# Causal masks of the SSD decay tiles: from products on TensorE to adds on VectorE

### Which function is being tuned?

```python
def segsum(a):
    T = a.shape[-1]
    cs = jnp.cumsum(a, axis=-1)
    diff = cs[..., :, None] - cs[..., None, :]
    mask = jnp.tril(jnp.ones((T, T), dtype=bool))
    return jnp.where(mask, diff, -jnp.inf)
...
    Lm = jnp.exp(segsum(a))
    y_diag = jnp.einsum("bclgn,bcsgn,bgjcls,bcsgjp->bclgjp", Cc, Bc, Lm, X)
...
    y_f, s_f = ssd_scan(xs, dt[:, :, 0], A[0], Bm, Cm, init_f.astype(jnp.float32))
    flip = lambda t: t[:, ::-1]
    y_b, s_b = ssd_scan(flip(xs), flip(dt[:, :, 1]), A[1], flip(Bm), flip(Cm), init_b.astype(jnp.float32))
    y = y_f + flip(y_b) + d_skip.astype(jnp.float32)[:, None] * xs
```

### Which lines change?

The two -1e30 tiles become plain float32 in SBUF, swapped in their source since the product with the identity transposed them, and the identity copy for that product goes. `seg` is left with its one product per bank. A new DVE step `mask(i)` adds the mask tile to both PSUM banks of tile `i` and writes the sum to SBUF. ACT then takes the exponentials in place in SBUF, and the PSUM banks come free after the mask step rather than after the exponentials. The even tiles rotate over three buffers (`EmF`; the third is `tmp`). In the scan loop DVE issues the masks of head `h+1` before it waits for the exponentials of head `h`.

```diff
--- before.py
+++ after.py
@@ -298,11 +298,12 @@
             o = t * P + (4 if t == NS else 0)
             return slice(o, o + P)
 
+        EmF = [Em[:, 0, :], Em[:, 2, :], tmp[:, :, :].rearrange("p a b -> p (a b)")[:, 0:TOK]]
+
         csT = [nc.alloc_sbuf_tensor_at("csT_a", [P, 3 * P], F32R, offset=cst_at + 4 * C_LE), nc.alloc_sbuf_tensor_at("csT_b", [P, 2 * P], F32R, offset=par_at)]
         hsel = nc.alloc_sbuf_tensor_at("hsel", [P, 64], F32R, offset=par_at + 8 * P)
-        ident_r = nc.alloc_sbuf_tensor_at("ident_r", [P, P], F32R, offset=cst_at + 4 * C_MEAN)
-        bar = [nc.alloc_sbuf_tensor_at("bar_f", [P, P], F32R, offset=cst_at + 4 * C_LT),
-               nc.alloc_sbuf_tensor_at("bar_b", [P, P], F32R, offset=cst_at + 4 * C_GT)]
+        bar = [nc.alloc_sbuf_tensor_at("bar_f", [P, P], F32, offset=cst_at + 4 * C_GT),
+               nc.alloc_sbuf_tensor_at("bar_b", [P, P], F32, offset=cst_at + 4 * C_LT)]
 
         ident = cst[:, C_ID:C_ID + P]
         m_le, m_ge = cst[:, C_LE:C_LE + P], cst[:, C_GE:C_GE + P]
@@ -340,7 +341,7 @@
             row_ready xin_ready ent_done up_copied gq_ready silu_ready hid_ready hidT_ready out_ready scattered
             dtr_mm dt_a dt_b dt_c da_ready cum_mm ex_ready cumT_mm csT_high csT_ready lead_ready bar_ready cproj_mm raw_ready cconv_ready xf_ready xtr_mm xs_a xs_v
             z_mm z_silu hT_high hT_low wx_high wx_low wz_high wz_low y_z rms_a rms_b ytr_mm yT_ready out_mm out_added 
-            seg_mm exp_m w_ready yd_mm yd_added xw_ready off_mm off_added st_mm prev_ready
+            seg_mm masked exp_m w_ready yd_mm yd_added xw_ready off_mm off_added st_mm prev_ready
             st_out y_stored""".split()
 
         s = {n: sem(n) for n in names}
@@ -1008,15 +1009,12 @@
                 def seg(i):
                     n = 16 * g + i
                     if n >= 2:
-                        pe.wait_ge(s["exp_m"], NT * (n - 1))
+                        pe.wait_ge(s["masked"], n - 1)
                     j = 32 * (i % 2) + HG * g + i // 2
                     pick = hsel[:, j:j + 1].broadcast_to([P, P])
-                    eye = ident_r[:, :].rearrange("p (a b) -> p a b", a=1)
                     for q in range(2):
                         out = bank[2 * q + n % 2][:, 0:(3 - q) * P]
-                        pe.matmul(out.rearrange("p (a b) -> p a b", b=P), bar[i % 2][:, :],
-                                  eye.broadcast_to([P, 3 - q, P]), start=True, stop=False)
-                        ins = pe.matmul(out, pick, csT[q][:, :], start=False, stop=True)
+                        ins = pe.matmul(out, pick, csT[q][:, :], start=True, stop=True)
                     ins.then_inc(s["seg_mm"], 1)
 
                 def ydiag(h):
@@ -1025,7 +1023,7 @@
                         pe.wait_ge(s["yd_added"], H - 1)
                     pe.wait_ge(s["w_ready"], H + 1)
                     for c in range(NT):
-                        ins = pe.matmul(bank[4 + h % 2][:, c * HD:(c + 1) * HD], Em[:, 2 * (h % 2), c * P:(c + 1) * P],
+                        ins = pe.matmul(bank[4 + h % 2][:, c * HD:(c + 1) * HD], EmF[h % 3][:, c * P:(c + 1) * P],
                                         xs[:, c, h * HD:(h + 1) * HD], start=True, stop=True)
                     ins.then_inc(s["yd_mm"], 1)
 
@@ -1034,7 +1032,6 @@
                 else:
                     ssd_turn(g, 3)
                     pe.wait_ge(s["raw_ready"], 6)
-                    pe.wait_ge(s["bar_ready"], 3)
                     seg(0)
                     seg(1)
                     ssd_turn(g, 4)
@@ -1509,9 +1506,8 @@
                     A(Ex[:, c, :], bank[(7, 7, 6, 6, 5)[c]][:, o:o + 192], ACT.Exp).then_inc(s["ex_ready"], 1)
                 A(csT[0][:, :], bank[4][:, 0:3 * P], ACT.Copy).then_inc(s["csT_high"], 1)
                 A(csT[1][:, :], bank[5][:, 192:192 + 2 * P], ACT.Copy).then_inc(s["csT_high"], 1)
-                A(ident_r[:, :], ident, ACT.Copy).then_inc(s["bar_ready"], 1)
-                A(bar[0][:, :], m_lt, ACT.Copy, scale=-1e30).then_inc(s["bar_ready"], 1)
-                A(bar[1][:, :], m_gt, ACT.Copy, scale=-1e30).then_inc(s["bar_ready"], 1)
+                A(bar[1][:, :], m_lt, ACT.Copy, scale=-1e30).then_inc(s["bar_ready"], 1)
+                A(bar[0][:, :], m_gt, ACT.Copy, scale=-1e30).then_inc(s["bar_ready"], 1)
 
             def ssd_scan(g):
 
@@ -1524,11 +1520,12 @@
                     H = HG * g + i // 2
                     if H >= 2:
                         act.wait_ge(s["yd_mm"], H - 1)
-                    act.wait_ge(s["seg_mm"], n + 1)
+                    act.wait_ge(s["masked"], n + 1)
                     j = 32 * (i % 2) + H
+                    em = Em[:, i % 4, :] if i % 2 else EmF[i // 2 % 3]
                     for c in range(NT):
-                        src = bank[2 * (c // 3) + n % 2][:, (c % 3) * P:(c % 3 + 1) * P]
-                        A(Em[:, i % 4, c * P:(c + 1) * P], src, ACT.Exp, bias=lead[:, c, j:j + 1]).then_inc(s["exp_m"], 1)
+                        out = em[:, c * P:(c + 1) * P]
+                        A(out, out, ACT.Exp, bias=lead[:, c, j:j + 1]).then_inc(s["exp_m"], 1)
                 if g == 0:
                     act.wait_ge(s["z_late"], 32)
                 for t in range(3):
@@ -2192,11 +2189,32 @@
                                            bank[4 + h % 2][:, 0:NT * HD].rearrange("p (t d) -> p t d", d=HD),
                                            ALU.mult, ALU.add).then_inc(s["yd_added"], 1)
 
+                def mask(i):
+
+                    n, h = 16 * g + i, i // 2
+                    dve.wait_ge(s["seg_mm"], n + 1)
+                    if h >= 3 and i % 2 == 0:
+                        dve.wait_ge(s["yd_mm"], HG * g + h - 2)
+                    if i == 0:
+                        dve.wait_ge(s["bar_ready"], 2)
+                    em = Em[:, i % 4, :] if i % 2 else EmF[h % 3]
+                    for q in range(2):
+                        m = 3 - q
+                        ins = V.tensor_tensor(em[:, 3 * P * q:3 * P * q + m * P].rearrange("p (a b) -> p a b", b=P),
+                                              bank[2 * q + i % 2][:, 0:m * P].rearrange("p (a b) -> p a b", b=P),
+                                              bar[i % 2][:, :].rearrange("p (a b) -> p a b", a=1).broadcast_to([P, m, P]),
+                                              ALU.add)
+                    ins.then_inc(s["masked"], 1)
+
                 dve.wait_ge(s["xs_a"], TURNS * (g + 1))
                 dve.wait_ge(s["xs_v"], TURNS * (g + 1))
                 if g:
                     dve.wait_ge(s["ytr_mm"], NT * g)
                     dve.wait_ge(s["rms_a"], g)
+                else:
+                    dve.wait_ge(s["z_stored"], 16 * (2 * NT - 2))
+                mask(0)
+                mask(1)
                 wz_rest(g, 0)
                 wz_rest(g, 1)
                 for h in range(HG):
@@ -2205,11 +2223,14 @@
                         wz_rest(g, 3)
                     if g == 0 and h in (2, 4):
                         x_final(XN_ORDER[3 + (h - 2) // 2])
+                    if h < HG - 1:
+                        mask(2 * h + 2)
+                        mask(2 * h + 3)
                     n = 16 * g + 2 * h
-                    a = 2 * (h % 2)
+                    w = EmF[h % 3]
                     dve.wait_ge(s["exp_m"], NT * (n + 2))
-                    link(V.tensor_tensor(Em[:, a, :], Em[:, a, :], Em[:, a + 1, :], ALU.add))
-                    V.tensor_tensor(Em[:, a, :], Em[:, a, :], CB, ALU.mult).then_inc(s["w_ready"], 1)
+                    link(V.tensor_tensor(w, w, Em[:, 2 * (h % 2) + 1, :], ALU.add))
+                    V.tensor_tensor(w, w, CB, ALU.mult).then_inc(s["w_ready"], 1)
                     if h >= 2:
                         y_evac(h - 2)
                 y_evac(HG - 2)
```

### What did one profiled run look like?

How to read it: one execution, slowest core, us unless ns; L and a number is a source line. 1 busy time by engine, 2 the same in 40 slices (tenths; PEclk the granted TensorE clock), 3 DMA queues, 4 the chain that set the end, 5 groups by cost and what they waited for, 6 DMA issues and landing times.

```text
span 2153.3 us, 37388 instructions
## 1 busy us (share of the span) xinstructions
PE 2001.8 (93%) x16084; PEld 1246.8 (58%) x16084; DVE 1317.1 (61%) x2394; ACT 480.2 (22%) x1101; POOL 213.4 (10%) x176
## 2 busy tenths in 40 slices
PE   8999689999999999988999999999979999999994
PEld 5554367355555334478697797786743555653433
DVE  1999986455446445367785684776954544554534
ACT  3121254100000000155354245235330000000002
POOL 1000003200000000100201101111050000000000
PEclk9999799999999999979999999999989999999997
DMA  8366705899999999922024123231289999999995
GB/s 349 137 232 262 326 0 219 343 403 397 394 394 406 394 398 403 369 74 77 30 101 105 59 71 77 98 79 30 96 353 405 396 392 394 406 396 392 407 401 165
DMA packets 85558, 561.56 MB, mean 261 GB/s; under 512 B 9361, under 2 KB 14497, under 8 KB 29457
## 3 DMA queue, kind: packets, MB, share of 16 engines
q1 hardware_dynamic: 71456, 508.88, 58.9%
q0 software_dynamic: 12496, 45.05, 8.4%
q10 hardware_dynamic: 1440, 5.24, 0.6%
HBM read 522.96 MB, written 36.18 MB: 260 GB/s over the span
## 4 chain that ended last, share of the span: by engine, by line
PE 64%; DMA 16%; DVE 14%; ACT 4%; issue 2%; SPq 0%; ACTq 0%; POOL 0%; DVEq 0%; POOLq 0%
PE bank L744 16%; DVE scr L1774 9%; DMA ring<-w_moe 8%; PE bank L746 7%; DMA scr<-w_moe 4%; PE bank L776 3%; PE bank L772 3%; PE bank L900 3%; PE bank L901 3%; PE bank L903 3%; PE bank L779 2%; ACT scr L1531 2%; PE bank L1123 2%; PE bank L1118 2%; PE bank L1119 2%
## 5 line engine op out<-in xcount | busy, mean ns | idle before, releaser
L744 PE MATMUL bank<-scr 128*32 128x512 f32 (+1 forms) x2592 | 379.1, 594 | 7.5 <-DMA scr<-w_moe 7.5
L746 PE MATMUL bank<-scr 128*32 128x512 f32 (+1 forms) x864 | 378.7, 594 | 0.0
L1845 DVE STREAM_TRANSPOSE scr<-scr 32x256 f32<-32x256 f32 x360 | 156.7, 435 | 344.8 <-DMA scr<-h_rows,slot_i 334.3
L744 PE MATMUL bank<-ring,scr 128*32 128x512 f32 (+1 forms) x2016 | 297.2, 596 | 14.1 <-DMA ring<-w_moe 12.8
L746 PE MATMUL bank<-ring,scr 128*32 128x512 f32 (+1 forms) x672 | 296.9, 596 | 0.0
L1291 ACT ACTIVATE tmp<-bank 80x512 f32<-80x512 f32 x64 | 34.5, 588 | 944.7 <-PE bank L746 944.7
L744 PEld LDWEIGHTS bank<-scr 128*32 128x32 f32 (+1 forms) x2592 | 101.3, 106 | 180.0 <-issue 143.2
L1774 DVE SCALAR_TENSOR_TENSOR scr<-scr,par 128x640 f32<-128x640 f32 x240 | 196.6, 881 | 2.1
L1845 DVE STREAM_TRANSPOSE scr<-tmp 32x256 f32<-32x256 f32 x384 | 167.2, 435 | 12.2
L744 PEld LDWEIGHTS bank<-ring,scr 128*32 128x32 f32 (+1 forms) x2016 | 78.4, 106 | 159.6 <-issue 104.5
L772 PE MATMUL bank<-scr 128*32 128x512 f32 (+1 forms) x864 | 151.1, 601 | 5.1 <-DVE hT L1893 2.5
(11 more groups left out here) (313 smaller groups left out, 3819.4 us busy)
## 6 DMA issues: line engine op xcount, KB each, us to landing
scr<-w_moe SPq DMA_DIRECT2D x216, 1024.0 KB, 27.5
ring<-w_moe SPq DMA_DIRECT2D x168, 1024.0 KB, 27.7
ring<-w_stream SPq DMA_DIRECT2D x38, 2048.0 KB, 10.0
ring<-w_stream SPq DMA_DIRECT2D x11, 1024.0 KB, 5.1
X<-z_rows SPq DMA_DIRECT2D x15, 512.0 KB, 6.1
h_rows<-scr ACTq DMA_DIRECT2D x10, 512.0 KB, 6.2
z_rows<-X POOLq DMA_DIRECT2D x10, 512.0 KB, 6.2
ln_gb<-ln_rows POOLq DMA_DIRECT2D x3, 1024.0 KB, 12.4
```

The costliest lines, as they stand in the source:

```text
L744: pe.matmul(bank[b0 + i][g:g + m, :], xin[E % 2][:, k, g:g + m], w[:, i * 512:(i + 1) * 512], start=(k == 0), stop=(k == KC - 1))
L746: ins = pe.matmul(bank[b0 + i][96:96 + n, :], xin[E % 2][:, k, o:o + n], w[:, 3 * 512:4 * 512], start=(k == 0), stop=(k == KC - 1))
L1845: V.transpose(dst[q:q + 32, :, o:o + 32], src[o:o + 32, :].rearrange("p (k c) -> p k c", c=P)[:, :, q:q + 32]).then_inc(done, 1)
```

### How long did it take before?

| what | value |
|---|---|
| median of 3 runs | 2155.23 us (2154.26 to 2159.12) |
| the profiled execution's own time | 2155.17 us |
| its span in the profile | 2153.3 us |
| PE busy | 2001.8 us, 93% |
| DVE busy | 1317.1 us, 61% |
| ACT busy | 480.2 us, 22% |
| L1531, exponentials, 320 of them | 87.9 us busy |
| chain that ended last | PE 64%, DMA 16%, DVE 14%, ACT 4% |

### Faster or slower?

Change in run time: +1.7%.

The kernel became slower: 2194.02 us median (2189.81 to 2196.58, 4 runs) beside 2154.74 us (2151.66 to 2159.12, 4 runs), ratio 1.0173, 95% interval 1.0155 to 1.0192. The profiled execution spans 2193.0 us, against 2153.3 before. The prediction had the sign but not the size: +11 us forecast, +39 measured, outside the range.

What follows compares the result with a forecast made beforehand. The prediction took DVE to bound the scan loop, at about 4.3 us a head. Its sum was 4 x 2.4 + 4.7 = 14 us, less some overlap: 2155 + 11 = 2166 us, range 2154 to 2177.

Steps and rivals of the forecast that it cites:

- The loop becomes one of DVE, at about 4.3 us a head: Scan loop: DVE's work plus a wait sets the pace, eating PE's saving and adding 0.2 us a head.
- The wait that the forecast put at 0.4 us: Scan loop: each head's second mask waits for a decay product that PE issues behind y_diag, some 0.4 us more.
- the forecast's 28 heads: Scan layer: the head count over which a loop of 3.7 us a head was to give 11 us back.
- Forecast 3.9 us a head: DVE in the scan loop: masks about 1.75 us, old passes 1.65 and evacuation about 0.5, together 3.9 us a head.
- where 1.75 was said: DVE in the scan loop: four mask adds from PSUM a head, overlapped, take about 1.75 us.
- the way to the other side that the forecast named: Scan loop: DVE's adds overlap better, early decay product keeps ahead, 3.7 us a head, 2146 us; faster by over 0.2%: 0.12.
- the removed product pays 0.45 us a head: PE chain in the scan loop: the first L1017 product costs 0.45 us, much of it latency that L1019 inherits.
- the two subtractions that now stand between masks: Stage start: head 1's two 128x1024 DVE subtractions, 1.2 to 1.4 us each, hidden before, cause 1.8 us delay.
- the two layer-norm steps of group 0: Group 0's loop: two layer-norm finishes on DVE, whose 4.7 us are no longer hidden.
- 2.4 us a group: Each scan group: loss from the later start, the loop and the tail, about 2.4 us.

### Why the time rose, and why the prediction had the sign but not the size

**The main cause.** The change turned a loop that PE and ACT shared into a ring that crosses from DVE to PE and back once for each head. The multiplication on DVE is followed by an evacuation, which the diagonal products on PE wait for; behind them stands the decay product of the odd tile; DVE waits for that one, masks it, adds and multiplies. That takes 4.70 us a head, against 4.11 us before, with DVE busy for only 79% of it and PE for 72%. With nothing changed but the order of one product on PE (the odd decay product ahead of the diagonal ones) a head took 3.64 us, and the kernel 2165.5 us instead of 2191 to 2194. That is 26 to 28 us less, beside a loss of 35 to 39; 22.6 of them lie in the scan layer's profile, where 34.2 had been lost. With nothing changed but the evacuation, put ahead of the masks on DVE, a head took 4.31 us and the kernel 2172.0 us. The two parts of the ring each show in the time by themselves. At 0.59 us a head over before, the ring comes to an estimated 17 us for 28 heads, half of what the layer lost; in groups 1 and 2 the seven steps from the first diagonal product to the eighth lost 4.2 us each time. The rest is in the starts and ends of the stages, in group 0's extra work and in a second cost, the collisions below.

**"The loop becomes one of DVE, at about 4.3 us a head": this is the step that failed.** The sum put the evacuation into DVE's work but not into the path. It was seen that the second mask waits for a product that stands behind the diagonal ones; it was not seen that the diagonal ones wait for the evacuation of two heads before, since both use one PSUM bank, and that DVE runs this behind the multiplication. The wait that the forecast put at 0.4 us measured 0.97, and the head 4.70. So the loop was neither DVE's nor PE's but the ring's. That the kernel with the evacuation moved took 4.31 us a head is no support for the 4.3: there it was 3.64 us of DVE work and 0.67 of waiting, and not 3.9 and 0.4. The 0.4 us by which the head was too short make some 11 us over the forecast's 28 heads, of the 28 us by which the whole fell short; the rest is chiefly what it had no term for: the collisions and the clock that hangs on them (11.2 us of the layer came back with the POOL pair held back), and 4 to 6 us outside the layer, which stay open.

**DVE's own work was sized well.** Forecast 3.9 us a head, measured 3.64 where DVE was never idle: two masks of a tile pass in 0.80 us, 1.60 a head, where 1.75 was said. Because 3.64 is below 4.11, more work on DVE was not in itself a reason to be slower; the way to the other side that the forecast named (3.7 us a head) was real, but for another order of issue, and even there the kernel took 2165.5 us and was no faster than before. (Its sum, 2155 less 11, is also 2144 and not the 2146 that was written.)

**What PE's saving is worth.** The forecast said that the removed product pays 0.45 us a head but leaves much of that to its neighbour. With the product left out and no mask in its place a head took 3.81 us, 0.30 us less than before, and the layer 9.5 us less in the profiled run. The median of ten runs fell by only 2.2 us, inside its interval; where the rest went stays open.

**The starts of the stages.** The forecast named the two subtractions that now stand between masks, and the two layer-norm steps of group 0: 2.4 us a group and 4.7 more in group 0, 14 us together. Measured were 11.2, 6.6, 6.5 and 9.9 us, 34.2 together. Group 0 lost 4.6 us more than groups 1 and 2, near the 4.7 of the forecast, but in part by luck: its loss holds a collision of 2.3 us that the forecast did not have. With the ring opened groups 1 to 3 were only 1.3, 0.5 and 0.1 us over before, and group 0 still 9.6. That this 9.6 is made of the two layer-norm steps (2.4 us each on DVE) and a collision (2.3 us) is read from DVE's timeline; no run took the steps out.

**Not in the forecast at all: a collision of DVE with POOL.** A pair of POOL multiplications runs once in each group. Before, they fell into DVE's idle time. Now DVE has work there, and an add beside them took 3.15 us instead of 0.82; the other groups have a like case each (2.4 to 3.5 us instead of 0.8 to 1.2). With these two held back to the end of the stage the kernel took 2177.1 us, 14 to 17 us better than the changed kernel, while the steady head stayed at 4.70 us. Of these, 11.2 us lie in the scan layer. This is a second cost, but not one to be added to the first: with both edits the kernel took 2174.7 us, 9 us worse than with the ring opened alone. The held-back pair then met the last multiplication (1.58 us instead of 0.82), but the scan layer explains only 2.8 of the 8.2 us between these two profiles; the rest stays open.

**Nor was the clock.** The granted clock over the stage fell from 0.95 to 0.85 and in the last group to 0.73 (levels of 1.2 and 2.4 GHz, of which a stretch is a mixture); in the steady loop of group 2 it stayed at 1.00. The lower level stood mostly behind PE's waits at the start and end of a stage, and there the ten diagonal products took up to 2.40 us at a granted clock of 0.50, instead of 1.33 at 1.00. In group 0 that adds to what a late DVE instruction costs: behind the stretched add PE had been idle for 3.36 us and they took 2.40 us; once the POOL pair was held back, it was idle for 1.59 us and they took 1.33. In group 3 the first ones took 2.37 us with the collision and without it. How much of the loss is clock alone was not measured apart from what made PE wait.

### What carries over to other kernels?

When work moves to another engine, add up the ring and not the engines: follow one result through every handshake, with the reuse of each bank or buffer as an edge of its own, until it comes back to itself, and put a number to each edge. In such a ring the order of issue can be worth more than the work: one product moved ahead on PE was worth about 27 us here, with the same instructions, while leaving the removed product's work out of the kernel before gave 9.5 us in the layer at best. And idle time on an engine may be what keeps another engine's instructions from being in its way; whoever fills it should look at what ran beside it.

### What did the runs show of the hardware that was not expected?

A DVE instruction with two SBUF operands and a POOL one with the same did not overlap: in group 0 an 0.82 us add took 3.15 us beside 2.05 us of POOL work. In each of the four groups the DVE instruction ended behind the POOL pair by nearly its own length: 0.70 and 0.69 us for the adds, 1.09 for the two subtractions of 1.22. The Trainium skill, SBUF — State Buffer, section "SBUF: two separate sides", says that DVE and GpSimd share a pair of ports as an exclusive lock, that a DVE instruction with two SBUF inputs takes it too against a GpSimd one that reads SBUF, and that the loser blocks. By that rule the add waits out the POOL pair, 0.82 + 2.05 = 2.87 us; the trace agrees within 0.3 us. The page also has the one that starts first keep the ports. In group 0 the add's record starts 0.4 us ahead of the first POOL record and it is yet the add that is stretched, so the starts in the trace do not bear that part out.

ACT reads SBUF more slowly than PSUM. Ten exponentials of 128x128 took 2.69 us from PSUM in the kernel before, and 3.04 us in place in SBUF in the one after (timelines of ACT):

```profile
1320.42 2.69 ACT L1531 ACTIVATE scr<-bank,scr 128x128 f32<-128x128 f32 x10 [1.41 <-PE bank L1028]
```

```profile
1349.19 3.04 ACT L1528 ACTIVATE scr<-scr 128x128 f32<-128x128 f32 x10 [1.67 <-PE bank L1026]
```

That is 35 ns more for each. The Trainium skill, Perfetto Trace Analysis, section "Optimizing Scalar/DVE Operations", gives an access overhead for ScalarE of about 93 ns on SBUF and 51 ns on PSUM, a difference of 42 ns; the traces agree in sign and nearly in size. It costs nothing here, since ACT waits in every head.
